# Sparse attention's threshold search: ScalarE takes the last pieces of a row's counts, and a bracket penalty becomes one VectorE operation

## The chip, the cores and the metric

The program runs on one core of one Trainium2 chip. A core has five engines with instruction queues of their own: TensorE (PE in the profile, its weight loads apart as PEld), VectorE (DVE), ScalarE (ACT), GpSimd (POOL) and SyncE (SP, which issues DMAs). An engine takes its queue in order, and engines wait for each other on semaphores. The metric is the device time of one execution in microseconds, the median of the runs: 6337.09 us for the kernel before (3 runs, 6336.35 to 6340.17).

## The reference, cut to what matters

One step of a hybrid decoder layer: a combined input projection, three kinds of attention, an output projection. The change touches the second kind, the sparse attention of the 4096 prompt tokens. Each query has an indexer score for every earlier token, keeps the 256 best of them, and attends to these alone:

```python
def _dsa_attend(q, qi, wi, pos_q, k, v, ki, topk):
    dots = jnp.einsum('nthd,nsd->ntsh', qi.astype(f32), ki.astype(f32)) * IDX_DIM ** -0.5
    score = jnp.einsum('ntsh,nth->nts', jax.nn.relu(dots), wi.astype(f32)) * IDX_HEADS ** -0.5
    admissible = jnp.arange(L)[None, :] <= pos_q[:, None]
    score = jnp.where(admissible[None], score, -jnp.inf)
    _, sel = lax.top_k(score, topk)
    ...
    s = jnp.einsum('ntkgd,ntjkd->ntkgj', qg, kg) * HEAD_DIM ** -0.5
    s = jnp.where(sel_ok[:, :, None, None, :], s, -jnp.inf)
    p = jax.nn.softmax(s, axis=-1)
    return jnp.einsum('ntkgj,ntjkd->ntkgd', p, vg).reshape(N, T, B_Q)
```

There are 8 indexer heads and 6 attention heads of 64 columns.

## The kernel before, in words

`build` runs five stages in turn: `project_tokens`, `attend_window`, `attend_sparse`, `attend_sampled`, `project_out`. Only `attend_sparse` is changed; in the profiled execution it fills about 2415 to 5440 us.

**Tiles and slots.** The queries go in 32 tiles of 128 rows. Tile T sees 128(T+1) keys, cut into `n_chunks(T)` chunks of at most 512. Each of its 6 heads takes one *slot* per chunk, so a tile has 6 slots (T under 4) to 48 slots (T from 28 on). While the slots of tile T run, three tiles are in work at once: the attention of T, the search for the 256 best keys of tile t = T+1, and the indexer scores of T+2. All engines walk the same list of slots (`in_order`). In a slot

- TensorE transposes the probabilities of two heads back (`turn`, L1045), multiplies queries by one chunk of keys (`scores`, L1019), does this slot's share of the indexer products (`index`, L1028), and multiplies the turned probabilities by values (`values`, L1055);
- ScalarE copies the turned probabilities out of PSUM (`pT_out`, L1095), exponentiates 1024 columns in every second slot (`exps`, L1087), and applies relu to the indexer products (`relus`, L1104);
- VectorE adds the selection's bias and takes the running minimum (`biased`, L1172), adds weighted relu results to the indexer score X (`add_index`, L1202 and L1205), and does its share of the search.

`scores` and `index` write into a ring of four PSUM banks (`SC`, `bank(r)`). A bank is free again when the engine that reads it is through: VectorE's `biased` for a chunk of scores, ScalarE's relu for an indexer product. So TensorE stands about two slots ahead of VectorE at most; when VectorE is late, the next indexer product waits for `p_mc`, the output of `biased`. ScalarE is bound in another way: `values` of slot s+1 needs the `pT_out` of slot s.

**The search.** It finds for each row a threshold that between 248 and 255 of its scores pass, then picks the rest one by one. `search_parts(t)` lists its parts in order: `centre`, `begin`, eight counts, the masks, the eights, `take`, `bias`. A row of scores is cut into `pieces(t)` of 1024 columns, at most four, the last one of 128 to 1024 columns. Tiles 2 to 7 have one piece, 8 to 15 two, 16 to 23 three, 24 to 31 four. Each count of each piece is one part, each mask and each eight too. `parts_here` spreads the parts evenly over the slots of tile T by their number: part i of N goes to slot i(ns-1)//N, the last to the last slot. A part's weight plays no role in it.

- Four *statistics* are passes over the whole row on ScalarE: the mean in `centre`'s slot (L1113), the mean deviation in `begin`'s slot (L1117), and two sums of signs (L1122) in the slots of the first and second count. VectorE waits for the first in `centre` (L1210) and for the second in `begin` (L1215).
- A *count* compares a piece with the threshold and sums (L1240). After its last piece VectorE adds the pieces' sums (L1246) and updates a bracket around the wanted threshold: the excess over the aim, with both signs (L1253), penalties of 1e30 for the bound on the wrong side (L1257), the sums with them (L1258), the minimum with the old bounds (L1261), and a new threshold (L1265 for the first count, L1267 to L1270 for the others). The second count also folds in the sums of signs (`around_zero`, L1226 to L1235). These are operations on 1 to 4 columns, and each waits for the one before it by the semaphore `step` (`link`).

The queue of ScalarE in a slot is `pT_out`, a head's output (L1132), `exps`, `relus`, then a statistic if one is due. That of VectorE is `biased`, the inverse of a head's sum (L1184, L1189), `add_index`, then the search's parts, then in a tile's last slot `finish`, whose end (`picked`) frees the row buffer for the next tile's first statistic.

Of the kernel before, what the change touches and what calls it, by code (L numbers as in the profile page):

```python
# [31 lines left out]
P = 128  # L32
# [738 lines left out]
def attend_sparse(nc, ins, outs, scr):  # L771
# [48 lines left out]
    def pieces(t):  # L820
        return spans(0, P * (t + 1), PIECE)

    def search_parts(t):

        cut = range(len(pieces(t)))
        return ([("centre",), ("begin",)] + [("count", k, i) for k in range(COUNTS) for i in cut]
                + [("mask", i) for i in cut] + [("eight", i) for i in cut] + [("take",), ("bias",)])
# [28 lines left out]
    for t in range(2, NT):  # L856
        n = len(pieces(t))
        first_step.append(first_step[-1] + 79 + SLOW_STEPS + (COUNTS + n if n > 1 else 0))

# [14 lines left out]
    with ExitStack() as ctx:  # L874
        def sb(name, shape, dt=F32):
            return ctx.enter_context(nc.sbuf_tensor("p_" + name, shape, dt))

        def sem(name):
            return ctx.enter_context(nc.semaphore("p_" + name))
# [20 lines left out]
        search = sb("search", [P, NT, 6])  # L900
        signs = sb("signs", [P, 20])
        top8, tops, vals = sb("top8", [P, 8]), sb("tops", [P, 32]), sb("vals", [P, 8])
# [17 lines left out]
            sem(n) for n in ("exp_done", "l_summed", "inv_ready", "p_turned", "pT_ready", "pv_done", "o_out"))  # L920
        step, stats, asked, told, picked = (sem(n) for n in ("step", "stats", "asked", "told", "picked"))
        block = ctx.enter_context(nc.Block())
# [154 lines left out]
        def _(act):  # L1077
# [29 lines left out]
            def statistic(t, i):  # L1107
# [11 lines left out]
                else:  # L1119
# [3 lines left out]
                                   accum_out=col[:, Z + i - 2:Z + i - 1]).then_inc(stats, 1)  # L1123

            def out(n):
                t, p = tile_of(n), n % 2
# [12 lines left out]
            for s, (n, g) in enumerate(in_order):  # L1139
# [7 lines left out]
                for part in parts_here(n, g):  # L1147
                    if part in STATISTIC_AT:
                        statistic(n // HEADS + 1, STATISTIC_AT.index(part))
            for s in range(len(in_order) - 2, len(in_order)):  # L1150
                out_if_last(turned_at(s))

        @block.vector
        def _(dve):
# [82 lines left out]
            def count(t, k, i):  # L1237
                a, w = pieces(t)[i]
                n = len(pieces(t))
                passed_ = dve.tensor_scalar(G[:, a:a + w], X[:, t % 2, a:a + w], c(W + 1), None, ALU.is_gt, ALU.add,  # L1240
                                            accum_out=c(CN + i) if n > 1 else c(CNT))
                if i < n - 1:
                    return
                link(passed_)
                if n > 1:
                    link(dve.tensor_scalar(c(CN_JUNK, n), c(CN, n), 1.0, None, ALU.mult, ALU.add, accum_out=c(CNT)))  # L1246
# [8 lines left out]
                if k == 0:  # L1255
                    dve.tensor_tensor(c(DEV), c(W + 2), c(SD), ALU.mult)
                link(dve.tensor_scalar(c(PEN, 2), c(W + 2, 2), 0.0, 1.0e30, ALU.is_lt, ALU.mult))  # L1257
                link(dve.tensor_tensor(c(W2, 4).rearrange("q (a b) -> q a b", a=2),  # L1258
                                       c(W, 4).rearrange("q (a b) -> q a b", a=2),
                                       c(PEN, 2).unsqueeze(1).to_broadcast([P, 2, 2]), ALU.add))  # L1260
                link(dve.tensor_tensor(c(V, 4), c(V, 4), c(W2, 4), ALU.min))  # L1261
# [877 lines left out]
def shape_tables():  # L2139
# [10 lines left out]
    def weight(dist):  # L2150
# [23 lines left out]
    signs = np.tile(np.concatenate([[-1, 1, 1, -1, 3, 5, 0, 0], TOPK - np.arange(1, 9),  # L2174
                                    [0, 0, -edge, edge]]), (P, 1)).astype(f)
    causal_s = np.where(np.arange(TDEC)[None, :] <= t, 0.0, NEG).astype(f)
# [57 lines left out]
```

## Time and profile before

| | |
|---|---|
| median of 3 runs | 6337.09 us |
| profiled execution | 6386.15 us, of it 6384.5 us span |
| busy, whole span | PE 5857.3 us (92%), DVE 3725.4 us (58%), ACT 2855.0 us (45%) |
| sparse stage, tiles 1 to 30 (2414.9 to 5380.1 us) | PE 2654.4, DVE 2553.9, ACT 1779.7 of 2965.2 us |

PE is marked busy until a matmul's modelled end, so a high share is not yet a full engine; idle time of PE and the granted clock say more. The search runs from tile T = 1 to 30, and the stage falls into four stretches by the number of pieces of the searched row: 2414.9 to 2703.0 us (one piece), to 3321.9 (two), to 4223.8 (three), to 5380.1 (four). Their bounds are the ends of the search of tiles 1, 7, 15, 23 and 31.

### The profile page before, as it was taken

What the parts mean: (1) busy time and instruction counts of PE and PEld (TensorE: products, weight loads), DVE (VectorE), ACT (ScalarE), POOL (GpSimd) and SP (SyncE); (2) the same over time, 40 slices, a digit from 0 to 9 for tenths busy, and PEclk for the clock granted to TensorE, in tenths of its full rate; (3) what the DMA queues carried; (4) which work ended last, traced back from release to release, by engine and by line L of the source; (5) the groups of instructions that cost most, each with busy time, mean ns of one, the idle gap of its engine ahead of it and who ended that gap; (6) DMA issues with size and microseconds to landing.
All of it is one profiled execution on the core that took longest, in us unless ns stands there. A gap on an engine that the chain in (4) does not pass through costs nothing. (4 is left out here: it accounts for less than half of the span.)

```text
span 6384.5 us, 79818 instructions
## 1 busy us (share of the span) xinstructions
PE 5857.3 (92%) x25717; PEld 3530.6 (55%) x25717; DVE 3725.4 (58%) x10857; ACT 2855.0 (45%) x6064; POOL 91.9 (1%) x172
## 2 busy tenths in 40 slices
PE   9999999998999976778889999999999999997998
PEld 4555555555667654445555565566666667543443
DVE  2111111112655557888888888888888887163554
ACT  1222222222545554455565666666666665321332
POOL 0000000000000010000000000000000000000000
PEclk9999999999999998899999999999999999788999
DMA  3111111115000012110000000000000000213443
GB/s 139 57 46 57 46 57 54 49 55 161 30 28 33 30 48 77 36 36 29 21 13 7 12 7 13 7 7 7 7 7 10 6 3 4 101 54 120 146 157 117
DMA packets 221254, 301.93 MB, mean 47 GB/s; under 512 B 38098, under 2 KB 176914, under 8 KB 220754
## 3 DMA queue, kind: packets, MB, share of 16 engines
q1 hardware_dynamic: 208514, 256.79, 12.6%
q0 software_dynamic: 12368, 40.71, 1.7%
q8 instruction: 170, 2.79, 0.2%
q14 instruction: 202, 1.65, 0.1%
HBM read 189.92 MB, written 120.08 MB: 49 GB/s over the span
## 5 line engine op out<-in xcount | busy, mean ns | idle before, releaser
L429 PE MATMUL t_zp<-t_w,t_xT 128*128 128x456 f32 (+1 forms) x3696 | 1412.0, 541 | 6.7 <-DVE t_w L363 6.0
L1028 PE MATMUL p_SC<-p_ikT,p_iq 128*128 128x512 f32 (+3 forms) x2272 | 1103.0, 589 | 256.0 <-DVE p_mc L1172 253.7
L1055 PEld LDWEIGHTS p_OP<-p_bv,p_PT 128*128 128x128 f32 x6336 | 866.9, 198 | 387.0 <-issue 341.4
L429 PEld LDWEIGHTS t_zp<-t_w,t_xT 128*128 128x128 f32 x3696 | 695.9, 190 | 662.7 <-issue 654.7
L1104 ACT ACTIVATE p_relu<-p_SC 128x512 f32<-128x512 f32 (+3 forms) x1136 | 629.8, 564 | 613.2 <-PE p_SC L1028 506.2
L1019 PE MATMUL p_SC<-p_bkT,p_bq 128*128 128x512 f32 (+3 forms) x1728 | 851.3, 575 | 26.1 <-DVE p_mc L1172 26.0
L1028 PEld LDWEIGHTS p_SC<-p_ikT,p_iq 128*128 128x128 f32 x2272 | 419.3, 196 | 824.4 <-DVE p_mc L1172 468.4
L1055 PE MATMUL p_OP<-p_bv,p_PT 128*128 128x64 f32 x6336 | 832.4, 274 | 9.8 <-ACT p_PT L1095 9.7
L1095 ACT ACTIVATE p_PT<-p_TP 128x512 f32<-128x512 f32 (+3 forms) x864 | 485.1, 562 | 480.2 <-PE p_TP L1045 479.0
L1240 DVE TENSOR_SCALAR_CACHE_REDUCE p_Y<-p_X,p_col 128x1024 bf16<-128x1024 f32 (+7 forms) x624 | 686.3, 1104 | 1.5
L1205 DVE SCALAR_TENSOR_TENSOR p_X<-p_relu,p_iw,p_X 128x1024 f32<-128x1024 f32 (+7 forms) x546 | 608.1, 1114 | 89.4 <-ACT p_relu L1104 82.2
L1172 DVE CUSTOM_DVE_ANT_0 p_S<-p_SC,p_bias 128x512 f32<-128x512 f32 (+3 forms) x864 | 555.7, 644 | 177.2 <-PE p_SC L1019 107.5
L231 ACT ACTIVATE t_z<-t_zp,t_rstd 128x456 f32<-128x456 f32 (+1 forms) x231 | 146.6, 635 | 1132.3 <-PE t_zp L429 1132.3
L1087 ACT ACTIVATE p_S<-p_S,p_negm 128x1024 f32<-128x1024 f32 (+7 forms) x480 | 477.5, 995 | 123.6 <-DVE p_mjunk L1178 85.5
L1045 PE MATMUL p_TP<-p_ident,p_S 128*128 128x128 f32 x3168 | 509.9, 281 | 18.2 <-ACT p_S L1087 18.0
L730 ACT ACTIVATE w_S<-w_S,w_o 128x256 f32<-128x256 f32 (+1 forms) x704 | 338.9, 482 | 416.9 <-DVE w_o L696 416.9
L2111 PE MATMUL f_zp<-f_w,f_mixT 128*128 128x512 f32 x1056 | 468.9, 603 | 0.0
L1045 PEld LDWEIGHTS p_TP<-p_ident,p_S 128*128 128x128 f32 x3168 | 397.0, 161 | 26.7 <-ACT p_S L1087 20.1
L705 DVE COPY w_PT<-w_TP 128x512 f32<-128x512 f32 (+1 forms) x352 | 226.6, 644 | 263.0 <-PE w_TP L640 262.9
L349 DVE COPY t_qT<-t_tp 128x512 f32<-128x512 f32 (+1 forms) x132 | 80.7, 653 | 488.1 <-PE t_tp L419 487.9
L658 PEld LDWEIGHTS w_OP<-w_v,w_PT 128*128 128x128 f32 x2052 | 250.6, 191 | 158.8 <-DVE w_PT L705 158.8
L2111 PEld LDWEIGHTS f_zp<-f_w,f_mixT 128*128 128x128 f32 x1056 | 202.4, 194 | 243.9 <-issue 243.9
(245 smaller groups left out, 5443.0 us busy)
## 6 DMA issues: line engine op xcount, KB each, us to landing
scr_qkT<-t_qT SPq DMA_DIRECT2D x33, 960.0 KB, 3.7
scr_part<-w_o POOLq DMA_DIRECT2D x96, 198.0 KB, 2.2
f_part<-scr_part SPq DMA_DIRECT2D x32, 594.0 KB, 4.7
t_x<-in_x_prompt SPq DMA_DIRECT2D x32, 512.0 KB, 3.8
f_gate<-scr_gate SPq DMA_DIRECT2D x32, 512.0 KB, 7.5
f_x<-in_x_prompt SPq DMA_DIRECT2D x32, 512.0 KB, 3.5
out_y_p<-f_y POOLq DMA_DIRECT2D x32, 512.0 KB, 6.8
p_iq<-scr_qkT SPq DMA_DIRECT2D x120, 128.0 KB, 2.9
```

What stands on the lines that cost most here:

```text
L429: mm = pe.matmul(bank(u, p, c)[:, 0:n], xT[:, p, k, :], w[:, k, a:a + n], start=(k == 0), stop=(k == KD - 1))
L1019: pe.matmul(bank(ring["B", n, g])[:, 0:w], bq[:, t % 2, n % HEADS, :], bkT[:, 512 * g:512 * g + w], start=True, stop=True).then_inc(s_read ...
L1028: pe.matmul(bank(ring["I", t, k])[:, 0:w], iq[:, t % 2, h, :], ikT[:, 512 * c:512 * c + w], start=True, stop=True).then_inc(s_ready, 1)
L1045: mm = pe.transpose(TP[m % 2][:, b, :], S[:, n % 3, c0:c0 + P], ident[:, :])
L1055: mm = pe.matmul(OP[n % 2][:, 0:HD], PT[:, m % 2, b, :], bv[:, 4 * g + b, s * HD:(s + 1) * HD], start=(g == 0 and b == 0), stop=(last and ...
L1087: act.activation(S[:, n % 3, a:b], S[:, n % 3, a:b], ACT.Exp, scale=-1.0, bias=negm[:, p:p + 1], accum_out=lparts[:, p, big:big + 1]).then ...
L1095: act.activation(PT[:, m % 2, 0:nb, :], TP[m % 2][:, 0:nb, :], ACT.Copy).then_inc(pT_ready, 1)
L1104: act.activation(relu[:, j % 3, 512 * (c % 2):512 * (c % 2) + w], SC[r % 4][:, 0:w], ACT.Relu, scale=0.5)\
L1172: dve.tensor_tensor_reduce(S[:, n % 3, cols], SC[r % 4][:, 0:w], bias[:, cols], -SCALE, -FAR, ALU.add, ALU.min, mc[:, p, g:g + 1]).then_in ...
L1205: dve.scalar_tensor_tensor(x, r, w, x, ALU.mult, ALU.add).then_inc(idx_added, 1)
L1240: passed_ = dve.tensor_scalar(G[:, a:a + w], X[:, t % 2, a:a + w], c(W + 1), None, ALU.is_gt, ALU.add, accum_out=c(CN + i) if n > 1 else c ...
L2111: mm = pe.matmul(zp[2 * p + i][:, :], mixT[:, p, k * P:(k + 1) * P], w[:, k, i * 512:(i + 1) * 512], start=(k == 0), stop=(k == KD - 1))
```

## The change

`lent(t)` pieces of a row, half their number rounded down (0, 1, 1, 2 for one to four pieces), are counted by ScalarE in the first seven of the eight counts: an activation Sign with the threshold as bias and a running sum. A sum of signs s over w columns stands for (s + w)/2 columns above. VectorE's sum of the pieces becomes a sum with weights 1 and 0.5 and w/2 as start value, and it waits for ScalarE's semaphore `counted` first. ScalarE waits for VectorE's `step` until the threshold of this count is there; it does its pieces at the end of the slot in which VectorE does its first piece of the same count. The last count stays on VectorE.

The two operations for the penalty become one: the maximum of the bound and -1e30 times the signed excess, which is the bound where the excess is positive and huge where it is negative.

`search_parts` has fewer parts by seven times `lent(t)`: 17 instead of 24, 27 instead of 34, 30 instead of 44. So the others are spread anew.

```diff
+    def lent(t):
+        return len(pieces(t)) // 2
+    def count_steps(t, k):
+        return 4 + (len(pieces(t)) > 1) + (1 if k == 0 else 4) + (6 if k == 1 else 0)
+    def counted_before(t, k):
+        return sum(lent(u) * (COUNTS - 1) for u in range(2, t)) + lent(t) * (k + 1)
     def search_parts(t):
         cut = range(len(pieces(t)))
-        return ([("centre",), ("begin",)] + [("count", k, i) for k in range(COUNTS) for i in cut]
+        return ([("centre",), ("begin",)]
+                + [("count", k, i) for k in range(COUNTS) for i in cut if k == COUNTS - 1 or i < len(cut) - lent(t)]
                 + [("mask", i) for i in cut] + [("eight", i) for i in cut] + [("take",), ("bias",)])
...
+            def count(t, k, i):
+                a, w = pieces(t)[i]
+                act.wait_ge(step, first_step[t] + 3 + sum(count_steps(t, j) for j in range(k)))
+                act.activation(G[:, a:a + w], X[:, t % 2, a:a + w], ACT.Sign, bias=col[:, W:W + 1],
+                               accum_out=col[:, CN + i:CN + i + 1]).then_inc(counted, 1)
...
+                for part in parts_here(n, g):
+                    if part[0] == "count" and part[1] < COUNTS - 1 and part[2] < lent(n // HEADS + 1):
+                        t = n // HEADS + 1
+                        count(t, part[1], len(pieces(t)) - lent(t) + part[2])
...
-                if i < n - 1:
+                own = n if k == COUNTS - 1 else n - lent(t)
+                if i < own - 1:
                     return
                 link(passed_)
-                if n > 1:
+                if own < n:
+                    dve.wait_ge(counted, counted_before(t, k))
+                    signed = sum(w for a, w in pieces(t)[own:])
+                    link(dve.tensor_tensor_reduce(c(CN_JUNK, n), c(CN, n), signs[:, 22 - own:22 - own + n], 1.0,
+                                                  signed / 2, ALU.mult, ALU.add, c(CNT)))
+                elif n > 1:
                     link(dve.tensor_scalar(c(CN_JUNK, n), c(CN, n), 1.0, None, ALU.mult, ALU.add, accum_out=c(CNT)))
...
-                link(dve.tensor_scalar(c(PEN, 2), c(W + 2, 2), 0.0, 1.0e30, ALU.is_lt, ALU.mult))
-                link(dve.tensor_tensor(c(W2, 4).rearrange("q (a b) -> q a b", a=2),
-                                       c(W, 4).rearrange("q (a b) -> q a b", a=2),
-                                       c(PEN, 2).unsqueeze(1).to_broadcast([P, 2, 2]), ALU.add))
+                link(dve.scalar_tensor_tensor(c(W2, 4).rearrange("q (a b) -> q a b", a=2),
+                                              c(W + 2, 2).unsqueeze(1).to_broadcast([P, 2, 2]), -1.0e30,
+                                              c(W, 4).rearrange("q (a b) -> q a b", a=2), ALU.mult, ALU.max))
```

The change shows on two engines. ScalarE's queue at the start of tile T = 19, which searches tile 20 (2688 columns, three pieces, one of 640 lent). Before; L1113, L1117 and L1122 are the statistics:

```order
L1104 ACTIVATE p_relu<-p_SC 128x512
L1113 ACTIVATE p_Y,p_col<-p_X 128x2688
L1117 ACTIVATE p_Y,p_col<-p_X,p_col 128x2688
L1095 ACTIVATE p_PT<-p_TP 128x512
L1132 ACTIVATE p_o<-p_OP,p_linv 128x64
L1104 ACTIVATE p_relu<-p_SC 128x512 x2
L1122 ACTIVATE p_Y,p_col<-p_X,p_signs 128x2688
```

And now; L1128, L1132 and L1137 are the statistics, L1110 is `pT_out`, L1102 `exps`, L1119 `relus`, L1144 the count:

```order
L1128 ACTIVATE p_Y,p_col<-p_X 128x2688
L1110 ACTIVATE p_PT<-p_TP 128x512
L1154 ACTIVATE p_o<-p_OP,p_linv 128x64
L1119 ACTIVATE p_relu<-p_SC 128x512 x2
L1132 ACTIVATE p_Y,p_col<-p_X,p_col 128x2688
L1110 ACTIVATE p_PT<-p_TP 128x512
L1102 ACTIVATE p_S,p_lparts<-p_S,p_negm 128x1024
L1119 ACTIVATE p_relu<-p_SC 128x512
L1137 ACTIVATE p_Y,p_col<-p_X,p_signs 128x2688
L1144 ACTIVATE p_Y,p_col<-p_X,p_col 128x640
```

The second statistic has moved from the first slot to the second, the third from the second to the third, and a count of 640 columns stands behind the third. On VectorE this is the second count of the same tile, from the `biased` and the inverse ahead of its last piece to `around_zero`. Before:

```order
L1172 ISA p_S,p_mc<-p_SC,p_bias 128x512
L1172 ISA p_mc 128x1
L1184 TENSOR_SCALAR p_ljunk,p_lsum<-p_lparts 128x3
L1189 RECIPROCAL p_linv<-p_lsum 128x1
L1240 TENSOR_SCALAR p_Y,p_col<-p_X,p_col 128x1024
L1240 TENSOR_SCALAR p_Y,p_col<-p_X,p_col 128x640
L1246 TENSOR_SCALAR p_col<-p_col 128x3
L1253 SCALAR_TENSOR_TENSOR p_col<-p_col,p_signs 128x2
L1257 TENSOR_SCALAR p_col<-p_col 128x2
L1258 TENSOR_TENSOR p_col<-p_col 128x4
L1261 TENSOR_TENSOR p_col<-p_col 128x4
L1226 TENSOR_SCALAR p_col<-p_col 128x2
```

And now, with L1198 for `biased`, L1210 and L1215 for the inverse, L1267 for a piece of a count, L1275 for the sum with weights, L1289 for the penalty:

```order
L1198 ISA p_S,p_mc<-p_SC,p_bias 128x512
L1198 ISA p_mc 128x1
L1210 TENSOR_SCALAR p_ljunk,p_lsum<-p_lparts 128x3
L1215 RECIPROCAL p_linv<-p_lsum 128x1
L1267 TENSOR_SCALAR p_Y,p_col<-p_X,p_col 128x1024
L1275 ISA p_col<-p_col,p_signs 128x3
L1275 ISA p_col 128x1
L1285 SCALAR_TENSOR_TENSOR p_col<-p_col,p_signs 128x2
L1289 SCALAR_TENSOR_TENSOR p_col<-p_col 128x4
L1292 TENSOR_TENSOR p_col<-p_col 128x4
L1252 TENSOR_SCALAR p_col<-p_col 128x2
```

The piece of 640 columns has left this queue, and of the five operations from the sum to the minimum one is gone.

## Rows read from the trace of the kernel before

**Rows 1.** Busy time by stretch: start:end length, each engine's us (instructions), clock, DMA.
```profile
2414.90:2703.00 288.10, 202.78 (x780) 125.60 (x780) 236.85 (x936) 129.31 (x318) 0.00 (x0) 0.84 0.14 40
2703.00:3321.90 618.90, 524.62 (x2419) 327.40 (x2418) 538.71 (x1720) 350.88 (x684) 0.00 (x0) 0.96 0.09 26
3321.90:4223.80 901.90, 835.78 (x4019) 530.24 (x4017) 785.27 (x2121) 561.59 (x1004) 0.00 (x0) 0.98 0.03 9
4223.80:5380.10 1156.30, 1091.18 (x5491) 721.21 (x5490) 993.12 (x2480) 737.95 (x1254) 0.00 (x0) 0.98 0.02 7
```
**Rows 2.** What PE waited for, one-piece stretch: us in total, times, longest us.
```profile
PE p_SC L1028 <- DVE p_mc L1172: 54.3, 21, 5.6
```
**Rows 3.** The same, two-piece stretch.
```profile
PE p_SC L1028 <- DVE p_mc L1172: 89.7, 70, 3.8
```
**Rows 4.** The same, three-piece stretch.
```profile
PE p_SC L1028 <- DVE p_mc L1172: 59.2, 64, 2.9
```
**Rows 5.** The same, four-piece stretch.
```profile
PE p_SC L1028 <- DVE p_mc L1172: 50.5, 34, 4.8
PE p_OP L1055 <- ACT p_PT L1095: 9.7, 6, 3.9
```
**Rows 6.** Busy time in counting slots of tiles 10 and 27, opening of tile 27.
```profile
2917.68:2956.89 39.21, 30.87 (x133) 18.84 (x131) 36.36 (x128) 17.48 (x37) 0.00 (x0) 0.92 0.08 23
4826.32:4899.45 73.13, 72.62 (x357) 46.51 (x356) 68.13 (x180) 44.35 (x80) 0.00 (x0) 1.00 0.00 1
4797.00:4807.20 10.20, 5.46 (x19) 3.60 (x18) 4.71 (x13) 9.90 (x12) 0.00 (x0) 0.69 0.01 2
```
**Rows 7.** Order of time, opening of tile 27: start, length, instruction [idle before, ended by].
```profile
4794.01 3.30 ACT L1113 ACTIVATE p_Y<-p_X 128x3712 bf16<-128x3712 f32 x1 [1.33 <-DVEq L1364]
...
4797.70 3.39 ACT L1117 ACTIVATE p_Y<-p_X,p_col 128x3712 bf16<-128x3712 f32 x1 [0.30 <-DVE p_col L1210]
...
4801.28 0.29 DVE L1215 TENSOR_TENSOR p_X<-p_X,p_causal 128x128 f32<-128x128 f32 x1 [3.62 <-ACT p_Y L1117]
...
4802.88 2.08 PE L1028 MATMUL p_SC<-p_ikT,p_iq 128*128 128x512 f32 x2 [4.74 <-DVE p_mc L1172]
```
**Rows 8.** Order of time, second count of tile 19's search.
```profile
3762.92 0.16 DVE L1246 TENSOR_SCALAR_CACHE_REDUCE p_col<-p_col 128x3 f32<-128x3 f32 x1
...
3765.84 0.22 DVE L1270 SCALAR_TENSOR_TENSOR p_col<-p_col,p_signs 128x2 f32<-128x2 f32 x1
...
3766.85 2.08 PE L1028 MATMUL p_SC<-p_ikT,p_iq 128*128 128x512 f32 x2 [2.25 <-DVE p_mc L1172]
```
**Rows 9.** Busy time right after that wait.
```profile
3766.85:3773.60 6.75, 6.75 (x17) 4.30 (x18) 5.82 (x9) 1.19 (x2) 0.00 (x0) 0.50 0.00 0
```
**Rows 10.** VectorE by line and shape, sparse stage: xcount | busy us, mean ns | idle before.
```profile
L1240 DVE TENSOR_SCALAR_CACHE_REDUCE p_Y<-p_X,p_col 128x1024 bf16<-128x1024 f32 x416 | 528.9, 1273 | 0.9
...
L1257 DVE TENSOR_SCALAR p_col<-p_col 128x2 f32<-128x2 f32 x210 | 35.3, 168 | 6.1
...
L1172 DVE CUSTOM_DVE_ANT_0 p_S<-p_SC,p_bias 128x128 f32<-128x128 f32 x48 | 13.9, 289 | 19.7 <-PE p_SC L1019 18.7
...
L1246 DVE TENSOR_SCALAR_CACHE_REDUCE p_col<-p_col 128x4 f32<-128x4 f32 x64 | 10.1, 158 | 2.2
...
L1240 DVE TENSOR_SCALAR_CACHE_REDUCE p_Y<-p_X,p_col 128x128 bf16<-128x128 f32 x24 | 8.2, 341 | 0.0
```
**Rows 11.** ScalarE by line and shape, 2414 to 3400 us.
```profile
L1122 ACT ACTIVATION_READ_ACCUMULATOR p_Y<-p_X,p_signs 128x1 f32 x30 | 6.1, 204 | 0.0
...
L1122 ACT ACTIVATE p_Y<-p_X,p_signs 128x1024 bf16<-128x1024 f32 x2 | 2.3, 1168 | 0.0
```
**Rows 12.** ScalarE by line, whole program.
```profile
L219 ACT ACT_TABLE_LOAD x32 | 41.1, 1283 | 0.6
```
**Rows 13.** Order of time on ScalarE in tile 19.
```profile
3756.41 2.53 ACT L1122 ACTIVATE p_Y<-p_X,p_signs 128x2688 bf16<-128x2688 f32 x1
3758.84 0.19 ACT L1122 ACTIVATION_READ_ACCUMULATOR p_Y<-p_X,p_signs 128x1 f32 x1
3758.93 0.59 ACT L1095 ACTIVATE p_PT<-p_TP 128x512 f32<-128x512 f32 x1
3759.41 1.15 ACT L1087 ACTIVATE p_S<-p_S,p_negm 128x1024 f32<-128x1024 f32 x1
```

More of the change, by code:

```diff
@@ L857, in attend_sparse @@
         n = len(pieces(t))
-        first_step.append(first_step[-1] + 79 + SLOW_STEPS + (COUNTS + n if n > 1 else 0))
+        whole = n > 1
+        first_step.append(first_step[-1] + 3 + sum(count_steps(t, k) for k in range(COUNTS - 1)) + 4 + whole
+                          + n + 1 + whole + 4 + SLOW_STEPS)
     ring, ring_users = {}, []
@@ L900, in attend_sparse @@
         search = sb("search", [P, NT, 6])
-        signs = sb("signs", [P, 20])
+        signs = sb("signs", [P, 24])
         top8, tops, vals = sb("top8", [P, 8]), sb("tops", [P, 32]), sb("vals", [P, 8])
@@ L920, in attend_sparse @@
             sem(n) for n in ("exp_done", "l_summed", "inv_ready", "p_turned", "pT_ready", "pv_done", "o_out"))
-        step, stats, asked, told, picked = (sem(n) for n in ("step", "stats", "asked", "told", "picked"))
+        step, stats, asked, told, picked, counted = (
+            sem(n) for n in ("step", "stats", "asked", "told", "picked", "counted"))
         block = ctx.enter_context(nc.Block())
@@ L2174, in shape_tables @@
     signs = np.tile(np.concatenate([[-1, 1, 1, -1, 3, 5, 0, 0], TOPK - np.arange(1, 9),
-                                    [0, 0, -edge, edge]]), (P, 1)).astype(f)
+                                    [0, 0, -edge, edge], [1, 1, 0.5, 0.5]]), (P, 1)).astype(f)
     causal_s = np.where(np.arange(TDEC)[None, :] <= t, 0.0, NEG).astype(f)
```

## The prediction

> **What bounds the kernel now.** I cut the sparse stage by the number of pieces of the searched row and read each engine's busy time and the granted clock [rows 1]. VectorE is busy 82%, 87%, 87% and 86% of the four stretches, ScalarE 45 to 64%. TensorE is marked busy 70%, 85%, 93% and 94%. So two engines share the bound, and the question is where which of them decides. The waits of TensorE answer it. Nearly all of them end on the same thing, an indexer product that waits for `biased` on VectorE: 54.3, 89.7, 59.2 and 50.5 us [rows 2 to 5], 253.7 us together. ScalarE holds TensorE only in the last stretch, by 9.7 us [rows 5].
>
> Each such wait has a second price. In tile 19 TensorE waits 2.25 us behind the long bracket of the second count [rows 8], and in the 6.75 us after it the granted clock is 0.50 [rows 9], which is 1.2 instead of 2.4 GHz: 3.4 us more. Over the stretches the clock lacks 16%, 4%, 2% and 2% [rows 1]: 46, 25, 18 and 23 us, 112 us. So waits and lost clock come to some 365 us of the stage's 2965 us; that is the most that any relief of VectorE could bring.
>
> Not all of it lies in the counts. Two windows show the difference between stretches [rows 6]. In the counting slots of tile 10 (two pieces) VectorE is busy 36.4 of 39.2 us and TensorE 30.9, with waits between its bursts: VectorE decides. In those of tile 27 (four pieces) TensorE is busy 72.6 of 73.1 us at full clock and VectorE 68.1: TensorE decides, and VectorE's work is covered. The waits of the last stretch lie elsewhere, in the opening of a tile, where ScalarE does its passes over the whole row one behind the other [rows 7]: 3.30 us, then 3.39 us, VectorE standing 3.62 us for the second one, then TensorE idle 4.74 us, because `biased` stands behind `begin` in VectorE's queue. In those 10.2 us ScalarE is busy 9.9 [rows 6].
>
> **The change, part by part.**
>
> *Pieces that leave VectorE.* A piece takes 0.341 us at 128 columns and 1.273 us at 1024 [rows 10], linear between, so 0.81 us in the mean of the eight widths that a last piece has. Two pieces: 8 tiles x 7 counts x 0.81 = 45 us. Three: 45 us. Four: the last piece, 45 us, and a whole one, 56 x 1.27 = 71 us, 116 us. The accumulator reads go with them, mostly under the next operation.
>
> *The penalty.* One operation of 0.168 us with 0.029 us before it goes [rows 10], 0.20 us in each of 210 chains: 8, 11, 11 and 11 us. What is left in its place is of the same kind, and I take its time to be unchanged.
>
> *The sum with weights* replaces L1246. The trace has this operation only at 128 columns and more (0.289 us), and L1246 at 4 columns (0.158 us) [rows 10]. So it costs between nothing and 0.13 us more, 168 times, at most 22 us; it has 2 to 4 columns, so I take the value next to L1246, nothing.
>
> VectorE thus loses 8, 56, 56 and 127 us in the four stretches. What does that bring?
>
> - One piece: VectorE decides nearly throughout; of 8 us I take 7.
> - Two pieces: the counting slots are bound by VectorE, but there are now 17 parts on the same slots instead of 24. A count with its chain is one part of about 3 us, where it was two parts, and the light masks and eights come later and wider. VectorE's load per slot while it counts hardly falls; the counting only ends sooner, and in the slots after it TensorE decides. I take 33 of the 56 us. Against that stands a new wait: in a tile's third slot the lent piece stands behind the third statistic in ScalarE's queue, and VectorE, which has only one piece of its own here, waits for it. About one us in each of 8 tiles, behind it `biased` of the next slot and so TensorE. Left are 25 us.
> - Three pieces: the second count is the heavy one. Between its sum and `biased` lie 3.2 us of chain [rows 8], and the 640-column piece ahead of it, some 0.9 us, goes now, with 0.2 us of the chain. The wait of 2.25 us shrinks to about 1.2, and if the clock then holds, the 3.4 us go too: 4.4 us in this tile. I take 3 us a tile for this count, 1 us for the other counts, and 1 us for the opening (below): 8 x 5 = 40 us.
> - Four pieces: the counts are covered by TensorE. There 127 us less on VectorE bring almost nothing, some 1 us a tile where a wait is left; 13 us with the opening.
>
> *The opening.* With fewer parts, `begin` moves from the first slot to the second in 16 searches (those of tiles 9 to 15, 17 to 20 and 24 to 28). Then `biased` of the second slot stands ahead of `begin` and no longer behind it, and the idle 4.74 us of tile 27 would mostly go. But ScalarE's work doesn't: the three passes now have a slot each, with `pT_out`, `exps` and `relus` between them, and a lent count behind the third. Going through tile 27's queues with the durations of the trace, I get four waits of 0.5 to 2.2 us in the first five slots, some 6 us together, instead of one of 4.74 us and 2 to 3 us of lost clock. So I take 1 to 2 us for the shorter rows of three pieces and under 1 us for four.
>
> *What ScalarE gains in work.* A sign pass takes 1.168 us at 1024 columns with 0.204 us for the sum [rows 11], and 2.53 us at 2688 [rows 13], so 0.82 ns a column. 56 lent last pieces cost 1.0 us each, the whole ones 1.37 us: 56, 56 and 133 us. ScalarE's share rises to 66%, 69% and 75%. In the mean it has room; the lent pieces stand behind the slot's relus, so they delay the next slot's `pT_out`, and that is needed only at the end of the slot after. The 73.1 us of tile 27 [rows 6] are 21 slots, 3.5 us each, so there are about 4 us of room. New waits of ScalarE for VectorE's chain cost nothing as long as the count and its forerunner lie in different slots, as they do but for tiles 8 and 16.
>
> One rule of the Trainium skill would speak against the whole move. ScalarE: Activation LUTs, section "What ACT_TABLE_LOAD costs": each switch to a function of another table set costs a load of about 1283 ns and a drain of about 1380 ns. The trace shows such loads in other stages, 1.283 us each [rows 12], but a sign pass followed by a copy and an exponential with no load and no gap between [rows 13]. So here they share a set and the sum has no term for it; with a switch on either side of each of the 168 lent counts it would be 336 x 1.283 = 431 us, a rival below.
>
> **The sum.** 7 + 25 + 40 + 13 = 85 us, against the profiled execution of 6386.15 us. The median of the runs is 49 us (0.8%) lower than that; a gain of 85 us carries over whole. 6337 - 85 = 6252, and I say 6250 us.
>
> **The rivals.**
>
> A, the forecast: VectorE's relief pays where it decides, and TensorE or ScalarE covers the rest. 6195 to 6305 us. 0.71.
>
> B, more: the openings shrink as well, since no wait is long enough any more to drop the clock. 16 tiles x 5 us on top of 85: 6170 us. For it: the 4.74 us wait has VectorE's queue as its cause [rows 7]. Against it: ScalarE is busy 9.9 of those 10.2 us [rows 6]. 0.11.
>
> C, nothing: the gain in the counts is taken back in the openings and by the heavier count slots; 20 us or less are left, 6317 to 6345 us. For it: where the waits of the last stretch lie. Against it: tile 10's counts [rows 6]. 0.09.
>
> D, slower: ScalarE becomes late. Behind the third and fourth statistic of a row now stands a lent count, 3.4 + 2.2 us in one slot of tile 27. Past the 4 us of room, TensorE waits in `values` and VectorE in `add_index`. A burst that costs a wait like that of [rows 8] costs 5.6 us. Two of these in 8 tiles and one in 8 more: 24 x 5.6 = 134 us, less 85: 6386 us. From 15 such bursts on it decides. For it: the 9.7 us that TensorE already waits for `pT_out` [rows 5]. Against it: ScalarE's share. 0.07.
>
> E, the table loads, 6337 - 85 + 431 = 6680 us, or a search that with signs misses its aim and falls back on its slow rounds in some tile: 0.02.
>
> Faster by over 0.2% (13 us, about what a measurement of this kernel can tell): A, B and a third of C, 0.85. Within 0.2%: the rest of C, 0.06. Slower: D and E, 0.09. The range for 8 in 10 takes A's and a little of B: 6185 to 6310 us.
>
> **What would show it right or wrong.** In the changed kernel's profile, TensorE's wait for `p_mc` falls most in the two- and three-piece stretches, by a third to a half, and the clock there rises by a point; the four-piece stretch stays within 25 us of 1156. VectorE's busy time falls by 220 to 250 us and ScalarE's rises by about 245 us. No table loads stand between the counts. After the second count of tile 19 the clock stays at 1.0. The forecast is wrong if TensorE's waits for `pT_out` or VectorE's for relus grow by more than the waits for `p_mc` fall (D), if the openings of tiles 17 to 28 lose their long wait (B), or if VectorE's wait for ScalarE's counts is more than about 10 us.

## The result, and the profile after

The changed kernel takes 6280.05 us, median of 6 runs (6255.36 to 6295.60), against 6338.12 us of the kernel before beside it (6 runs, 6329.85 to 6340.25): ratio 0.9907, 95% interval 0.9881 to 0.9934. That is faster by 58 us; the forecast was 87 us, 6250 us, with 6185 to 6310 as its range. The profiled execution took 6294.69 us, of it 6292.7 us span. The six runs lie in two groups, 6293 to 6296 us with a mean granted clock of 0.963 to 0.965 and 6255 to 6267 us with 0.969 to 0.972, and the median falls between them.

A word on names: "tile 27" below means the slots of tile 27, in which the row of tile 28 is searched, and the opening of a tile is its first slots; a search has the number of the searched tile. One correction: the part on the change says that ScalarE does its pieces in the slot of VectorE's first piece of a count. That holds for one lent piece; of two, the second stands in the slot of VectorE's second piece.

Busy time by stretch of the kernel after, as in [rows 1]. The columns are start:end length, then PE, PEld, DVE, ACT, POOL busy us (instructions), the granted clock of TensorE, DMA share, GB/s. The first stretch is cut some 6 us earlier than there.

```profile
2408.90:2695.90 287.00, 205.56 (x804) 128.69 (x803) 233.58 (x912) 132.71 (x330) 0.00 (x0) 0.84 0.17 45
2695.90:3281.00 585.10, 515.12 (x2418) 329.87 (x2417) 491.77 (x1552) 388.82 (x796) 0.00 (x0) 0.96 0.10 27
3281.00:4154.60 873.60, 823.01 (x4019) 529.11 (x4018) 739.61 (x1953) 597.98 (x1115) 0.00 (x0) 0.98 0.03 10
4154.60:5304.70 1150.10, 1089.11 (x5482) 717.67 (x5481) 884.05 (x2201) 828.73 (x1476) 0.00 (x0) 0.98 0.02 7
```

Against a second profile of the kernel before, cut in the same way (291.7, 618.2, 900.9 and 1156.9 us), the four stretches are shorter by 4.7, 33.1, 27.3 and 6.8 us, 71.9 us together; the forecast had 7, 25, 40 and 13, 85 us. Two profiles of the same code agree in these lengths to 1 to 4 us. The clock has not risen in any of the last three stretches.

What PE waits for in the kernel after: us in total, times, longest us. The rows are those of the two-, three- and four-piece stretch in turn, and answer to [rows 3 to 5].

```profile
PE p_SC L1043 <- DVE p_mc L1198: 67.0, 36, 5.3
...
PE p_SC L1043 <- DVE p_mc L1198: 42.9, 40, 2.9
PE p_OP L1070 <- ACT p_PT L1110: 3.8, 5, 1.1
...
PE p_SC L1043 <- DVE p_mc L1198: 40.0, 30, 4.0
PE p_OP L1070 <- ACT p_PT L1110: 12.7, 10, 3.9
```

The waits for `biased` fall by 25%, 28% and 21%; the wait for `pT_out` grows by 3 us in the last stretch, and in the three-piece stretch 3.8 us of it are new. Now the opening of tile 27, where [rows 7] had 4.74 us of idle TensorE; start, length, instruction, then the idle time of the engine before it and what ended it.

```profile
4712.51 3.30 ACT L1128 ACTIVATE p_Y<-p_X 128x3712 bf16<-128x3712 f32 x1 [1.31 <-DVEq L1395]
...
4716.95 1.12 PE L1043 MATMUL p_SC<-p_ikT,p_iq 128*128 128x512 f32 x2 [0.31 <-DVE p_mc L1198]
...
4717.43 3.40 ACT L1132 ACTIVATE p_Y<-p_X,p_col 128x3712 bf16<-128x3712 f32 x1
...
4722.56 1.12 PE L1043 MATMUL p_SC<-p_ikT,p_iq 128*128 128x512 f32 x2 [1.49 <-DVE p_mc L1198]
...
4726.22 1.13 PE L1043 MATMUL p_SC<-p_ikT,p_iq 128*128 128x512 f32 x2 [0.39 <-DVE p_mc L1198]
...
4728.06 1.10 PE L1070 MATMUL p_OP<-p_bv,p_PT 128*128 128x64 f32 x8 [0.72 <-ACT p_PT L1110]
...
4738.88 0.66 PE L1060 MATMUL p_TP<-p_ident,p_S 128*128 128x128 f32 x4 [2.89 <-ACT p_S L1102]
```

The long wait of the opening is gone: 0.31, 1.49, 0.39 and 0.72 us stand in its place, 2.91 us together. But 16 us after the second of them, at the second count, TensorE waits 2.89 us for ScalarE's exponentials, where it waited 1.36 us in the kernel before, and in the 7.12 us behind that wait the mean clock is 0.76:

```profile
4715.00:4738.00 23.00, 18.08 (x86) 10.65 (x85) 14.71 (x37) 23.00 (x33) 0.00 (x0) 1.00 0.01 2
4738.88:4746.00 7.12, 7.12 (x23) 3.78 (x24) 6.04 (x25) 4.85 (x10) 0.00 (x0) 0.76 0.00 1
```

ScalarE is busy throughout the 23 us of the first row. So the tile wins in its opening and pays a part of it back at its second count. The experiments take these two apart.

### The profile page after: what moved, and what is told of

It is laid out like the page before. It is cut to its first block and busy times, and to the rows that moved or that the text cites. A ratio compares the mean times of both kernels' runs of the same rounds, so it can differ in the third digit from the quotient of the medians.

```text
span 6292.7 us, 79758 instructions
## 1 busy us (share of the span) xinstructions
PE 5825.2 (93%) x25717; PEld 3524.6 (56%) x25717; DVE 3516.5 (56%) x10199; ACT 3020.9 (48%) x6512; POOL 92.3 (1%) x172
## 5 line engine op out<-in xcount | busy, mean ns | idle before, releaser
L1043 PE MATMUL p_SC<-p_ikT,p_iq 128*128 128x512 f32 (+3 forms) x2272 | 1092.9, 586 | 203.0 <-DVE p_mc L1198 199.1
L1119 ACT ACTIVATE p_relu<-p_SC 128x512 f32<-128x512 f32 (+3 forms) x1136 | 627.9, 566 | 417.7 <-PE p_SC L1043 395.2
L1198 DVE CUSTOM_DVE_ANT_0 p_S<-p_SC,p_bias 128x512 f32<-128x512 f32 (+3 forms) x864 | 555.2, 644 | 233.9 <-PE p_SC L1034 163.7
L1110 ACT ACTIVATE p_PT<-p_TP 128x512 f32<-128x512 f32 (+3 forms) x864 | 484.3, 561 | 366.6 <-PE p_TP L1060 365.1
L1102 ACT ACTIVATE p_S<-p_S,p_negm 128x1024 f32<-128x1024 f32 (+7 forms) x480 | 478.2, 996 | 67.1 <-DVE p_linv L1215 35.8
L1267 DVE TENSOR_SCALAR_CACHE_REDUCE p_Y<-p_X,p_col 128x1024 bf16<-128x1024 f32 (+6 forms) x400 | 482.0, 1205 | 1.0 <-issue 0.2
```

Of the source, the lines that this page charges most:

```text
L1043: pe.matmul(bank(ring["I", t, k])[:, 0:w], iq[:, t % 2, h, :], ikT[:, 512 * c:512 * c + w], start=True, stop=True).then_inc(s_ready, 1)
L1102: act.activation(S[:, n % 3, a:b], S[:, n % 3, a:b], ACT.Exp, scale=-1.0, bias=negm[:, p:p + 1], accum_out=lparts[:, p, big:big + 1]).then ...
L1110: act.activation(PT[:, m % 2, 0:nb, :], TP[m % 2][:, 0:nb, :], ACT.Copy).then_inc(pT_ready, 1)
L1119: act.activation(relu[:, j % 3, 512 * (c % 2):512 * (c % 2) + w], SC[r % 4][:, 0:w], ACT.Relu, scale=0.5)\
L1198: dve.tensor_tensor_reduce(S[:, n % 3, cols], SC[r % 4][:, 0:w], bias[:, cols], -SCALE, -FAR, ALU.add, ALU.min, mc[:, p, g:g + 1]).then_in ...
```

## The experiments

The change has three parts: the penalty in one operation, the lending of pieces to ScalarE, and the new spread of the parts over the slots. My theory was that lending brings most of the gain and the spread little either way.

**The changed kernel again.** No edit.

> The changed kernel once more, as the measure for the other three on the same chip. Theory 1 (VectorE's relief pays) and theory 2 (the new spread of the parts pays) both expect 58 to 85 us less than before.

6261.06 us (5 runs, 6255.40 to 6293.95), ratio 0.9878 (0.9864 to 0.9893). So the gain is 58 us in the first measurement and 76 us in this one, with 71.9 us in the stretches of the profiles.

**The penalty alone.**

```diff
     def lent(t):
-        return len(pieces(t)) // 2
+        return 0
```

> The bracket penalty in one operation and nothing else; no piece is lent and no part moves. 0.20 us less in 210 chains, 42 us of VectorE. Theory 1: it pays where VectorE decides, 7 us in the one-piece tiles and about half of 11 us in the two- and the three-piece ones, so 15 to 22 us less than before. Theory 2: at most 8 us.

6297.10 us, ratio 0.9945 (0.9924 to 0.9965): 40 us less than before, where the interval ends at 22 and 48 us. One dependent operation of 0.2 us taken from 210 chains is 41 us of work, and about all of it comes back, more than either theory had. The stretches are shorter by 4.7, 14.1, 15.0 and 12.3 us, so also where I had VectorE covered.

**Penalty and lending, without the new spread.** The lent pieces keep a part of their own on VectorE's list, which for a lent piece does nothing, and whose last one still starts the bracket. So every part stays in the slot it had.

```diff
     def search_parts(t):
-                + [("count", k, i) for k in range(COUNTS) for i in cut if k == COUNTS - 1 or i < len(cut) - lent(t)]
+                + [("count", k, i) for k in range(COUNTS) for i in cut]
...
-                passed_ = dve.tensor_scalar(...)
-                if i < own - 1:
+                if i < own:
+                    passed_ = dve.tensor_scalar(...)
+                    if i == own - 1:
+                        link(passed_)
+                if i < n - 1:
                     return
-                link(passed_)
```

> Penalty and lent counts, but every part of the search stays in the slot it had before; a lent piece leaves its slot without work for VectorE, and the bracket is updated where it was. Theory 1: most of the whole gain, 45 to 75 us less than before. Theory 2: no more than the penalty alone, and the openings (first slots of a tile) as long as before.

6232.54 us, ratio 0.9838 (0.9826 to 0.9851): 65 us less than the penalty alone, 29 us less than the whole change, and 104 us less than before, which is more than theory 1 allowed. Busy time of its last two stretches:

```profile
3271.70:4132.60 860.90, 818.06 (x4017) 528.55 (x4017) 737.02 (x1952) 596.56 (x1114) 0.00 (x0) 0.99 0.03 10
4132.60:5279.90 1147.30, 1085.15 (x5483) 721.19 (x5482) 882.73 (x2201) 831.47 (x1477) 0.00 (x0) 0.98 0.02 7
```

VectorE and ScalarE do the same work as in the changed kernel, to 3 us, and the three-piece stretch is 12.7 us shorter. So the spread, not the work, makes the difference.

The traces also show in which tiles. First this version, then the whole change, each from the end of the search of tile 23 to that of tile 28, and from there to that of tile 30:

```profile
4132.30:4849.60 717.30, 678.90 (x3324) 444.17 (x3324) 556.43 (x1369) 514.66 (x937) 0.00 (x0) 0.97 0.03 7
4849.60:5166.40 316.80, 302.28 (x1514) 197.79 (x1513) 242.39 (x576) 232.44 (x402) 0.00 (x0) 0.99 0.02 6
...
4154.30:4861.40 707.10, 675.61 (x3324) 437.89 (x3324) 557.63 (x1369) 514.15 (x937) 0.00 (x0) 0.99 0.03 8
4861.40:5192.50 331.10, 309.47 (x1513) 200.90 (x1513) 242.77 (x576) 231.05 (x402) 0.00 (x0) 0.97 0.02 6
```

In the five searches in which the new spread moves `begin` into the second slot, the whole change is 10.2 us faster; in the two behind them, where `begin` already stood there, it is 14.3 us slower; the last search differs by 1.4 us. The first is what the spread gains in openings, less what it costs in counting slots; the second is the cost alone. One thing is not parted here: in the old slots the bracket of a lent count also stands in a slot without a piece of VectorE in front of it, so that slot is lighter as well as later.

**Penalty and new spread, without lending.** The parts are spread as in the change, and VectorE counts the lent pieces itself, right behind its last own one. ScalarE's counts and the sum with weights are out.

```diff
-                passed_ = dve.tensor_scalar(G[:, a:a + w], X[:, t % 2, a:a + w], c(W + 1), None, ALU.is_gt, ALU.add,
+                for j in [i] if i < own - 1 else range(own - 1, n):
+                    a, w = pieces(t)[j]
+                    passed_ = dve.tensor_scalar(...)
```

> Penalty and the new spread of the parts, but no piece is lent: VectorE counts the last pieces itself, right behind its last own one. Theory 1: 10 to 30 us less than before, since the openings get shorter but the counting slots heavier. Theory 2: as fast as the whole change, 58 to 85 us less.

6425.34 us, ratio 1.0146 (1.0127 to 1.0165): 128 us more than the penalty alone, and 89 us more than before, so both theories missed. Heavier count slots cost much while VectorE still carries all pieces. Its four-piece stretch:

```profile
4219.60:5444.70 1225.10, 1112.20 (x5482) 726.50 (x5481) 990.12 (x2424) 735.71 (x1252) 0.00 (x0) 0.97 0.02 6
```

That is 80.5 us more than with the penalty alone, of 116.3 us in all stretches. Lending takes 75.0 us off this stretch here, while in the old slots it takes nothing off it. So whether TensorE covers VectorE's counts depends on the slots they stand in. By the medians lending takes 164 us off this version against 65 us in the old slots, and 29 us of the spread's 128 us are left. The versions measured beside one another, medians in us:

| | old slots | new spread |
|---|---|---|
| before | 6336.67 | |
| penalty | 6297.10 | 6425.34 |
| penalty and lending | 6232.54 | 6261.06 |

**Where the spread costs.** The second count of tile 28, the first of the two tiles that became slower, in the kernel after; engines and columns as above.

```profile
4888.49 3.49 ACT L1137 ACTIVATE p_Y<-p_X,p_signs 128x3840 bf16<-128x3840 f32 x1
4891.97 1.13 ACT L1144 ACTIVATE p_Y<-p_X,p_col 128x1024 bf16<-128x1024 f32 x1
4893.10 0.58 ACT L1119 ACTIVATE p_relu<-p_SC 128x512 f32<-128x512 f32 x1
...
4893.71 1.28 DVE L1231 SCALAR_TENSOR_TENSOR p_X<-p_relu,p_iw,p_X 128x1024 f32<-128x1024 f32 x1 [3.11 <-ACT p_relu L1119]
...
4896.23 0.16 DVE L1275 CUSTOM_DVE_ANT_0 p_col<-p_col,p_signs 128x4 f32<-128x4 f32 x1
...
4898.95 0.22 DVE L1301 SCALAR_TENSOR_TENSOR p_col<-p_col,p_signs 128x2 f32<-128x2 f32 x1
...
4899.96 2.07 PE L1043 MATMUL p_SC<-p_ikT,p_iq 128*128 128x512 f32 x2 [3.99 <-DVE p_mc L1198]
```

And the same place of the version in the old slots (its bracket lines are up to two higher):

```profile
4875.02 3.49 ACT L1137 ACTIVATE p_Y<-p_X,p_signs 128x3840 bf16<-128x3840 f32 x1
...
4880.24 1.29 DVE L1231 SCALAR_TENSOR_TENSOR p_X<-p_relu,p_iw,p_X 128x1024 f32<-128x1024 f32 x1 [2.92 <-ACT p_relu L1119]
...
4883.52 1.95 PE L1043 MATMUL p_SC<-p_ikT,p_iq 128*128 128x512 f32 x2 [1.96 <-DVE p_mc L1198]
...
4885.76 0.16 DVE L1277 CUSTOM_DVE_ANT_0 p_col<-p_col,p_signs 128x4 f32<-128x4 f32 x1
...
4888.28 1.02 PE L1043 MATMUL p_SC<-p_ikT,p_iq 128*128 128x512 f32 x2
```

In both, ScalarE's sign pass of 3.49 us and a lent piece stand ahead of a relu, and VectorE is some 3 us late with `add_index`. After the change the long bracket starts 7.7 us behind the sign pass, where VectorE has not caught up, and TensorE's wait is 3.99 us. In the old slots it starts 10.7 us behind it, one slot later; the lateness costs 1.96 us and the bracket none. Fewer parts on the same slots have moved two heavy things next to each other. This is read in one tile; that the other slower tiles lose their time in the same way is not shown.

**Lending nothing in four-piece rows**, on top of the version in the old slots: `lent` is `len(pieces(t)) // 2 if len(pieces(t)) < 4 else 0`.

> Penalty and lent counts in the old slots, but nothing is lent in the four-piece tiles, whose counts TensorE covers. Theory: the same time as with lending there (within 10 us), with some 130 us less work on ScalarE and 116 us more on VectorE. Rival: lending pays there too, 15 to 40 us slower without.

6232.24 us, ratio 0.9850 (0.9826 to 0.9873), the same as with it. These rows hold 116 of the 206 us that VectorE was to be spared by lending, and in the old slots giving them back moves nothing: TensorE covers them there.

**Openings in slots of their own.** On top of the old slots, an empty part behind `centre` and one behind `begin` in the searches where two of them shared a slot (tiles 8 to 20, 24 to 28), so the three passes of ScalarE lie in different slots (in tile 8 the first two still share one); the counts keep about their old places, since the list has two parts more and not fewer.

```diff
+        room = len(slots[t - 1]) - 1
+        parts = 4 + (COUNTS + 2) * len(cut)
+        gap = [("gap",)] if len(cut) > 1 and room // parts == 0 else []
-        return ([("centre",), ("begin",)]
+        return ([("centre",)] + gap + [("begin",)] + gap
```

> Penalty and lent counts with the parts in their old slots, and an empty part behind centre and one behind begin in the searches where both stood in one slot (tiles 8 to 20 and 24 to 28). Theory 1 (the new spread wins in the openings and loses in the counting slots): the openings get shorter as in the whole change, the counts stay as with the old slots, 10 to 30 us less than with the old slots, so 115 to 135 us less than before. Rival: with a count part more in the first slots behind it the opening's wait only moves on; no less than with the old slots.

6195.15 us (5 runs, 6185.06 to 6209.18), ratio 0.9778 (0.9765 to 0.9792). It beats both kernels and the version in the old slots, and at 138 us less than before it is a little past theory 1. Its stretches, the last two:

```profile
3272.50:4124.00 851.50, 812.56 (x4016) 521.44 (x4015) 736.82 (x1952) 595.40 (x1115) 0.00 (x0) 1.00 0.03 10
4124.00:5251.80 1127.80, 1076.88 (x5484) 713.26 (x5483) 882.49 (x2201) 826.83 (x1477) 0.00 (x0) 0.99 0.02 7
```

9.4 and 19.5 us shorter than in the old slots, with the clock one point up in each; the two-piece stretch, with eight of the searches, is only 1.7 us shorter. Its tile 27 opens as in the kernel after:

```profile
4678.17 1.12 PE L1046 MATMUL p_SC<-p_ikT,p_iq 128*128 128x512 f32 x2 [0.31 <-DVE p_mc L1201]
...
4683.78 1.13 PE L1046 MATMUL p_SC<-p_ikT,p_iq 128*128 128x512 f32 x2 [1.49 <-DVE p_mc L1201]
...
4713.06 1.13 PE L1046 MATMUL p_SC<-p_ikT,p_iq 128*128 128x512 f32 x2 [1.60 <-DVE p_mc L1201]
```

0.31 and 1.49 us again, but between them and the 1.60 us TensorE waits for nothing: the 2.89 us at the second count is gone. From the end of the search of tile 23 to that of tile 28, and on to that of tile 30:

```profile
4123.70:4819.60 695.90, 670.29 (x3326) 436.22 (x3324) 556.24 (x1368) 510.01 (x937) 0.00 (x0) 0.99 0.03 8
4819.60:5138.30 318.70, 302.59 (x1515) 197.86 (x1513) 242.45 (x577) 232.46 (x402) 0.00 (x0) 0.99 0.02 6
```

Against the old slots that is 21.4 us less and 1.9 us more. So the gain lies in the tiles whose opening was moved. The changed kernel had a part of it, and gave it back in the tiles behind them.

**The first sign pass later as well**, at the first count's last piece, on top of this:

```diff
-            STATISTIC_AT = [("centre",), ("begin",), ("count", 0, 0), ("count", 1, 0)]
+            def statistics_at(t):
+                return [("centre",), ("begin",), ("count", 0, len(pieces(t)) - 1), ("count", 1, 0)]
```

> As the run with the empty parts, and the first pass of signs stands in the slot of the first count's last piece, no longer of its first. Theory: ScalarE's passes set what is left of the openings in the four-piece tiles; 5 to 20 us less than without this step. Rival: the pass meets the second pass of signs and the long chain of the second count, and it is as slow or slower.

6199.46 us, ratio 0.9789 (0.9775 to 0.9802): no gain. By its trace the two- and three-piece stretches are 6.6 and 2.6 us shorter and the four-piece one, which the theory was about, 6.0 us longer.

**The same openings without lending in four-piece rows.**

> The run with the empty parts, but nothing is lent in the four-piece tiles. With the parts in their old slots lending there changed nothing. Theory: it changes nothing here either, 6185 to 6205 us, since TensorE covers these counts and the openings hold no count's end. Rival: with the openings spread, what is left in these tiles is ScalarE's work, so taking 130 us off it gives 5 to 20 us more.

6222.36 us (6 runs, 6208.21 to 6250.77), ratio 0.9811 (0.9785 to 0.9837). That is above the version with lending in all rows and outside what theory and rival had, though the two intervals just overlap; the kernel before took 6345.20 us beside this run and 6333.25 us beside the other. But its four-piece stretch, the only one that the edit touches, has the same length by the traces, 1127.8 us in both; the profiles differ behind the search, 967 against 956 us from there to the end, in code that the edit leaves alone. So the edit shows no effect where it acts, and why the median is higher stays open.

**The kernel before again**, for a second profile.

> The kernel before once more, for a second profile of it. The sparse stage should take the same time as in the first profile to within 5 us, whatever theory holds; a difference tells how much of a profile's time is the execution's own.

6335.36 us, a single run. The stretches from the end of the search of tile 7 on agree with the first profile to 1 us. It gave the stretches used above, and the last section.

## Why the prediction was right, and where it was not

The sign and the place (VectorE's relief pays where VectorE decides) held, and the total came near. But two terms were mis-sized, and the new spread, which the sums for three and four pieces had as a gain in the openings and as nothing elsewhere, was a loss. By stretch (one to four pieces), in us of the profiles:

| | one | two | three | four | sum |
|---|---|---|---|---|---|
| forecast | -7 | -25 | -40 | -13 | -85 |
| penalty | -4.7 | -14.1 | -15.0 | -12.3 | -46.1 |
| lending, old slots | -0.4 | -25.7 | -25.0 | +2.7 | -48.4 |
| new spread | +0.4 | +6.7 | +12.7 | +2.8 | +22.6 |
| whole change | -4.7 | -33.1 | -27.3 | -6.8 | -71.9 |

**The penalty.** "8, 11, 11 and 11 us" of work was right; that only a share of it would show was wrong. Of 41 us some 40 came back, in the four-piece stretch too. There the counts of tile 27 in [rows 6] hid VectorE, but [rows 5] still had 50.5 us of waits for `biased`, and a chain that is shorter ahead of `biased` shortens them. Over the stage TensorE's waits for `biased` fell by 25.4 us (251.7 in the second profile of before, 226.3), and its busy time for the same matmuls by 16.3 us (2656.0 to 2639.8), as less time at half clock would bring (the mean clock of the two-piece stretch is 0.97 against 0.95).

**Lending.** In the old slots VectorE's busy time fell by 40 and 39 us in rows of two and three pieces (45 forecast for each), and 25 us each came of it, much the share that the step for two pieces took (33 of 56); in rows of four pieces nothing came, as the forecast had it, though in the new spread lending was worth 75 us there. The wait of VectorE for lent counts in two-piece rows, "about one us in each of 8 tiles", was 6.5 us. The sum with weights takes 0.161 to 0.165 us at 2 to 4 columns, 0.007 us more than L1246 at 4 columns in [rows 10], so the end I took of its two bounds was right. The 224 lent passes take 0.872 us in the mean, and no table load stands in the sparse stage of the changed kernel, so rival E's price did not arise. The rule of the Trainium skill (ScalarE: Activation LUTs, section "What ACT_TABLE_LOAD costs") asks for a load at every switch to a different set; the trace, with no load, agrees with it if signs, relus and exponentials share one set. Two rows, the first by line and shape, the second by line with its shapes together:

```profile
L1275 DVE CUSTOM_DVE_ANT_0 p_col<-p_col,p_signs 128x4 f32<-128x4 f32 x56 | 9.2, 165 | 11.3 <-ACT p_Y L1144 9.5
...
L1144 ACT ACTIVATE p_Y<-p_X,p_col 128x1024 bf16<-128x1024 f32 (+7 forms) x224 | 195.3, 872 | 137.6 <-DVE p_col L1301 135.9 <-DVE p_col L1296 1.5
```

**The step that failed** is the three-piece sum, "3 us a tile for this count, 1 us for the other counts, and 1 us for the opening": 40 us expected, 27.3 measured. It put what the new spread does to the counting slots at nothing and credited it with the opening; by the table the spread cost 12.7 us there, openings included. For tile 19 the forecast came true. In the kernel after, at the place of [rows 8, 9]:

```profile
3711.46 1.12 PE L1043 MATMUL p_SC<-p_ikT,p_iq 128*128 128x512 f32 x2 [1.72 <-DVE p_mc L1198]
```

and behind it

```profile
3713.70:3717.50 3.80, 3.80 (x20) 2.37 (x19) 3.66 (x12) 1.82 (x4) 0.00 (x0) 1.00 0.01 2
```

The wait is 1.72 us (2.25 before, 1.2 forecast), and the clock stays at 1.00. But one tile was read for all. In the searches of tiles 21 to 23, whose openings the spread does not move, the whole change takes 8.7 us more than the version in the old slots by the traces, and in four-piece rows tile 28 above shows how a second count becomes dearer. With old slots and the same lending, the stretch comes to 15.0 + 25.0 = 40.0 us: the forecast's number, without the part of the change that it credited.

**The opening.** "Under 1 us" for four-piece rows was too small. Openings by themselves bring 19.5 us over the five four-piece tiles that they touch, 3.9 us each; the 9.4 us over the five of three pieces, 1.9 us each, are as forecast. My walk through tile 27 had four waits of some 6 us together; there are four, of 2.91 us together. So rival B's mechanism was there, and rival C's, the gain handed back at heavier count slots, was too. So was a trace of rival D's: the 2.89 us at tile 27's second count are ScalarE late behind a sign pass and a lent piece. In the changed kernel the loss outweighs the gain by 22.6 us, and the penalty brought some 20 to 30 us more than the 15 to 22 us that I expected of it. That these two errors largely cancel is why the total came out near, and it is luck.

**Two readings of before.** "ScalarE holds TensorE only in the last stretch" left out TensorE's waits for exponentials, 14.0 us in the one-piece stretch and 4.1 us in the last; and 26.0 us of waits of `scores` for `biased` stood beside the 253.7 us, so the waits behind the "365 us" were short. The sum uses neither.

**The signs that I named.** VectorE's busy time fell by 209 us (3725.4 to 3516.5; 220 to 250 forecast), ScalarE's rose by 166 us (2855.0 to 3020.9; 245 forecast). The lent passes and their accumulator reads take 239.7 us, near the forecast, but 74 us of that overlap with the instructions beside them. The four-piece stretch stayed near 1156 us and the clock behind tile 19's second count at 1.0, as forecast. The waits for `p_mc` fell by 25% and 28% in the two- and three-piece stretches and not by a third to a half, and the clock did not rise there. Three signs that should have told of a wrong forecast came up without deciding anything: VectorE's waits for relus grew by more than the waits for `p_mc` fell, its wait for ScalarE's counts was 16.0 us, above 10, and the openings of tiles like 27 lost their long wait. For the first, the row of the kernel after

```profile
DVE p_X L1231 <- ACT p_relu L1119: 162.4, 203, 4.1
ACT p_Y L1144 <- DVE p_col L1301: 135.9, 84, 4.8
...
DVE p_col L1275 <- ACT p_Y L1144: 16.0, 19, 4.5
```

on top stands against 82.2 us before; the second row is ScalarE's new wait for the threshold. The version in the old slots has 171.0 and 113.8 us in these two and is 29 us faster. So neither sum is a price: an engine with less to do waits more. That the second cost nothing, as I had it, is borne out that far; the sign was badly chosen, since it counted idle time on an engine that does not bound.

Over the whole stage the waits of TensorE for `biased` do follow the time: 253.7 us before, 226.3 with the penalty, 193.8 with lending in old slots, 199.1 after, 173.7 with the openings apart, and 283.9 in the version with the spread alone, the slowest.

## What to carry to other kernels

When parts are spread over slots by their number, taking some away moves all the others, so the move must be tried apart from the saving: here the saving brought 104 us, the move cost 29 us, and the old list with two empty parts in it brought 138 us in all. A short operation on a dependent chain that another engine waits for can be worth its whole time, even where the engine's busy share says that it is covered: here 41 us of work brought 40 us (22 to 48). Whether an engine's work is covered is a property of the slot it stands in: lending in four-piece rows brought nothing in the old slots and 75 us in the new spread. Judge such a change by the waits of the engine that bounds, and not by waits of engines that have become idle.

## What the runs showed of the hardware

**A stretch at half clock that comes and goes.** 138 us behind the end of the search, in the sampled attention that the change leaves alone, the same work runs at either level of the clock. The 33 us there in a profile of before,

```profile
5518.10:5551.10 33.00, 33.00 (x75) 12.97 (x74) 5.46 (x8) 4.97 (x12) 0.00 (x0) 0.50 1.04 367
```

in the second profile of before,

```profile
5511.90:5544.90 33.00, 33.00 (x135) 14.58 (x134) 9.14 (x21) 9.95 (x24) 0.00 (x0) 1.00 1.04 375
```

and in that of after.

```profile
5442.70:5475.70 33.00, 33.00 (x74) 12.79 (x74) 6.12 (x9) 4.97 (x12) 0.00 (x0) 0.50 1.05 366
```

TensorE is marked busy throughout in all three, at 1.2 GHz with 74 or 75 matmuls or at 2.4 GHz with 135. The clock falls to 0.50 at this place in all eleven profiles; it stays there for 14 to 17 us in eight of them and for 92 us in three, the first of before and both of the changed kernel. From the end of the search to the end of the program it is 1004.4 us in the first profile of before and 959.8 us in the second, 45 us less. That is most of the 49 us by which the profiled execution of before lay above its median. It very likely also explains the two groups of runs of the changed kernel. Half the clock lacking for 92 us is 0.007 of the mean over 6293 us, about what parts the mean clocks of the groups; both profiles are of runs in the upper group, and none of the lower was traced. What decides which level is granted is open.

**The length of a wait does not decide the clock.** In tile 28 with the openings apart, a wait of 1.97 us is followed by two indexer products in 1.13 us, at full clock, and one of 1.96 us, 22 us later, by two in 1.98 us:

```profile
4833.06 1.13 PE L1046 MATMUL p_SC<-p_ikT,p_iq 128*128 128x512 f32 x2 [1.97 <-DVE p_mc L1201]
...
4855.37 1.98 PE L1046 MATMUL p_SC<-p_ikT,p_iq 128*128 128x512 f32 x2 [1.96 <-DVE p_mc L1201]
```

I had taken a shorter wait as enough for the clock to hold, as in tile 19. It is not by itself, so a gain of clock can't be forecast from one wait.
